# Ring slots on 256-byte boundaries, exponentials ahead of the gathered blocks, and a gather from two parts

## The chip, the core and the metric

The kernel runs on one core of a Trainium2 chip. A core has TensorE (PE, matrix products into PSUM), VectorE (DVE), ScalarE (ACT), GpSimd (POOL) and SyncE (SP), whose queue issues the large transfers here. The metric is the device time of one execution in microseconds; lower is better.

## What is computed

One encoder layer for 256 tokens of width 1024 in fp32. A front part (RMSNorm, input projection, a Mamba-2 style mixer, latent attention, gated merge, output projection) gives a residual stream; a mixture of experts follows, which reads 384 MiB of weights:

```
x = x + merged @ w_o
h2 = rms_norm(x, g_ffn).reshape(256, 1024)
logits = h2 @ w_router + b_router               # 32 experts
top_vals, top_idx = top_k(logits, 4); gates = softmax(top_vals)
# for each expert e, the tokens that chose it:
gu  = xb @ w_gate_up[e] + b_gate_up[e]          # 1024 -> 2048
act = min(glu, 7) * sigmoid(1.702 * glu) * (clip(lin, -7, 7) + 1)
y   = act @ w_down[e] + b_down[e]               # 1024 -> 1024
x  += segment_sum(y * gates)
```

## The kernel before

The order of every engine is written out by hand, with semaphores between the engines. 256 tokens are two tiles `t` of 128; the width is eight blocks `k` of 128 (`KD`). The front part keeps the same three steps per product: PE fills a PSUM bank, ACT or DVE empties it, `filled` and `emptied` count them.

**The weight ring.** Every weight of the experts is read once, in slots of 1 MiB: 128 partitions by 2048 floats (8192 bytes in one run per partition). There are 16 ring places: six in the tensor `raw`, which the front part uses too, and ten in `raw_more`, which lies where the front part's `arena` was. An expert takes 12 slots (8 of `w_gate_up`, 4 of `w_down`), so 384 slots in all. Ten slots are loaded before the last two pairs of products of the front part and six more as its last loads are used; these 16 stand ready when the experts begin. From slot 16 on, SP's queue waits on `w_free`, issues the load of one slot (`load_slot`, line 407), and goes on; PE counts `w_free` up when it has read a slot. So the 17th slot is asked for when PE has finished the first.

Where the tensors lie follows from the order of their declaration. In the program before, `raw` begins at byte 16512 of each partition, which is 128 past a multiple of 256, and `raw_more` at byte 89376, which is 32 past one; a slot's 8192 bytes are a multiple of 256, so all places of a tensor have the same offset.

**The gather.** Experts go in groups of four, 64 places each (`CAP`). For a group DVE builds a 0/1 matrix `pick` (256 tokens by 256 places, `place_tokens`, line 1079, and later `pick_tokens`). PE's `gather(k)` multiplies block `k` of the normalised tokens `x2n` by it: two fp32 matmuls (`t` = 0 and 1) with `x2n` as the stationary and `pick` as the moving operand of 256 columns. ACT's `gathered(k, G)` (line 719) copies the bank to `xT` with the gain `gffn`. There are two banks, so gather `k` waits for the copy of `k` - 2. The first group's gathers stand at the start of the experts: gathers 0, 1, 2, slot 6; 3, 4, slot 7; 5, 6, slot 8; 7, then two transposes of the softmax gates (line 1604), then slot 9 (`first_half_slot(0, -1, j)` for `j` in 6 to 9). The slot of `j` needs the copies of blocks 2(j - 6) and 2(j - 6) + 1; the transposes need `give_ready` 1 and the copy of the last block.

**The gates' softmax.** When both tiles have chosen their experts (`choose`, lines 1056 to 1068, `top_done`), ACT takes two exponentials (line 775), which stand after its eight `gathered` copies. DVE then divides, builds `gates` and a `give` matrix (lines 1105 to 1111) and raises `give_ready`.

GpSimd has nothing to do after the front part's mixer.

Of the kernel before, what the change touches and what calls it, by code (L numbers as in the profile page):

```python
# [14 lines left out]
F32 = mybir.dt.float32  # L15
F32R = mybir.dt.float32r
# [3 lines left out]
ALU = mybir.AluOpType  # L20
# [3 lines left out]
P = 128  # L24
D = 1024
TOKENS = 256
TT = TOKENS // P
KD = D // P
# [30 lines left out]
CAP = 64  # L59
PASSES = TOKENS // CAP  # L60
ARENA = 32964
GE = 4
# [58 lines left out]
def build(nc, x, w_in, w_q_up, w_kv_up, w_ssd_out, w_mla_out, w_o, w_router, w_gate_up, w_down,  # L121
# [4 lines left out]
    with ExitStack() as ctx:  # L126
        def sb(name, shape, dt=F32, where=ctx):
            return where.enter_context(nc.sbuf_tensor(name, shape, dt))

        def sem(name):  # L130
            return ctx.enter_context(nc.semaphore(name))


        raw = sb("raw", [P, RAW, SLOT])
        resid = sb("resid", [P, TT, D])
        gffn = sb("gffn", [P, KD])
# [100 lines left out]
        front.close()  # L237


        raw_more = sb("raw_more", [P, RING - RAW, SLOT])  # L240
        x2n = sb("x2n", [P, TT, D])
        x_ = sb("x_", [P, TT * D])
        give = sb("give", [P, GE, TT, P])
        pick = sb("pick", [P, TT, GE * CAP])
        mid = sb("mid", [P, 3 * 512])
        gu = sb("gu", [P, 4, 2, CAP])
        sg = sb("sg", [P, 4, CAP])
# [71 lines left out]
        x2_rt = sem("x2_rt")  # L319
        x2_inv = sem("x2_inv")  # L320
        x2n_done = sem("x2n_done")
        wr_scaled = sem("wr_scaled")
        top_done = sem("top_done")
        top_exp = sem("top_exp")
# [133 lines left out]
        def _(pool):  # L458
# [83 lines left out]
            for t in range(TT):  # L542
                xh = xs[:, t, :].rearrange("p (h n) -> p h n", h=HEADS)
                pool.tensor_tensor(xh, xh, vec16[:, 2, :].unsqueeze(2).to_broadcast([P, HEADS, HD]),
                                   ALU.mult).then_inc(xskip_done, 1)


        @block.scalar
        def _(act):
# [35 lines left out]
            for n in range(4):  # L585
                t, part = n % 2, n // 2
                src = product(act, f"lat{n}")
                a, cols = (0, CA) if part == 0 else (CA, CB_)
# [23 lines left out]
            for n in range(6):  # L612
                src = product(act, f"xbc{n}").rearrange("p (c t) -> p c t", c=2)
                act.activation(xbcp[:, 2 * n:2 * n + 2, CONV - 1:PADW], src, ACT.Copy).then_inc(emptied["act"], 1)

            for n in range(4):
                t, s = n % 2, n // 2
# [4 lines left out]
            for n in range(6):  # L622
                t, s = n % 2, n // 2
                act.activation(qb[:, t].rearrange("p h n -> p (h n)")[:, 512 * s:512 * s + 512],
                               product(act, f"qup{n}"), ACT.Copy).then_inc(emptied["act"], 1)
            for n in range(8):
                t, s = n % 2, n // 2
# [13 lines left out]
            for n in range(4):  # L641
                t, h = n % 2, n // 2
# [6 lines left out]
            for n in range(8):  # L649
                t = n // 4  # L650
                src = product(act, f"acumb{n}")
                if n >= 4:
                    act.wait_ge(filled, INDEX[f"ydiag{(n - 4) // 2}"] + 1)
                for hh in range(4):
                    h = 4 * (n % 4) + hh
                    ins = act.activation(lmat[:, n % 4, hh, :], src[:, P * hh:P * hh + P], ACT.Exp,
                                         bias=sp[:, 6, t, h:h + 1])
# [4 lines left out]
            for n in range(6):  # L662
                src = product(act, f"qT{n}").rearrange("p (h t) -> p h t", h=4)
                t, part = n % 2, n // 2
# [13 lines left out]
            for n in range(6):  # L678
                src = product(act, f"kT{n}").rearrange("p (h t) -> p h t", h=4)
                t, part = n % 2, n // 2  # L680
# [31 lines left out]
            for n in range(4):  # L712
                t, h = n % 2, n // 2
                src = product(act, f"mT{n}").rearrange("p (k t) -> p k t", k=4)
                act.activation(mT[:, 4 * h:4 * h + 4, P * t:P * t + P], src, ACT.Copy).then_inc(emptied["act"], 1)
            def gathered(k, G):

                act.wait_ge(x_filled, G * KD + k + 1)
                act.activation(xT[:, k, :, :].rearrange("p i s -> p (i s)"), px[k % 2][:, 0:GE * CAP],  # L719
                               ACT.Copy, scale=gffn[:, k:k + 1]).then_inc(x_out, 1)  # L720
# [47 lines left out]
            root(1)  # L768
            normalised(1)

            for k in range(KD):
                gathered(k, 0)
            act.wait_ge(top_done, 2)
            for t in range(TT):
                act.activation(tg[:, t, 0:4], top[:, t, 0:4], ACT.Exp, bias=tg[:, t, 4:5],
                               accum_out=tg[:, t, 5:6]).then_inc(top_exp, 1)
            act.wait_ge(g_filled, 1)
            act.activation(giveT[:, GE - 1, :], psm[:, 0:TOKENS], ACT.Copy).then_inc(g_out, 1)
            act.wait_ge(routed, 1)
# [432 lines left out]
        def _(pe):  # L1212
# [12 lines left out]
            for n in range(4):  # L1225
                t, h = n % 2, n // 2
                pe.wait_ge(xn_done, t + 1)
                o = begin(f"hT{n}")
                for k in range(4):
                    kk = 4 * h + k  # L1230
                    ins = pe.transpose(o[:, P * k:P * k + P], xn[:, t, P * kk:P * kk + P], ident[:, :])
# [18 lines left out]
            for part, width in ((0, CA), (1, CB_)):  # L1250
                for t in range(TT):
                    ins = tokens_product(f"lat{2 * part + t}", hT, t, (slot, slot + 1), 0, width)
                slot += 2

            for s in range(3):
                for half in range(2):
                    n = 2 * s + half
                    o = begin(f"xbc{n}")
                    for c in range(2):
                        for k in range(KD):  # L1260
                            sl = slot + k // 4
                            if c == 0:
                                landed(sl)
                            cc = P * (2 * half + c)
                            ins = pe.matmul(o[:, TOKENS * c:TOKENS * c + TOKENS], front_slot(sl)[:, k % 4, cc:cc + P],  # L1265
                                            hT[:, k, :], start=(k == 0), stop=(k == KD - 1))
                    ins.then_inc(filled, 1)
                slot += 2
            for s in range(2):
                for t in range(TT):  # L1270
                    ins = tokens_product(f"z{2 * s + t}", hT, t, (slot, slot + 1), 0, 512)
# [3 lines left out]
            for n in range(4):  # L1275
                t, part = n % 2, n // 2
                c0, kk = (HEADS, 3) if part == 0 else (CA, 2)
                o = begin(f"latT{n}")
                for k in range(kk):
                    ins = pe.transpose(o[:, P * k:P * k + P], lat[:, t, c0 + P * k:c0 + P * k + P], ident[:, :])  # L1280
# [3 lines left out]
            for s in range(3):  # L1284
                for t in range(TT):
                    ins = tokens_product(f"qup{2 * s + t}", latT[:, 0:3], t, (slot,), 0, 512)
                slot += 1
            for s in range(4):
                for t in range(TT):
                    ins = tokens_product(f"kvup{2 * s + t}", latT[:, 3:5], t, (slot,), 512 * (s % 2), 512)  # L1290
# [11 lines left out]
            for n in range(4):  # L1302
                t, h = n % 2, n // 2
                o = begin(f"xsT{n}")
                for k in range(4):
                    ins = pe.transpose(o[:, P * k:P * k + P], xc[:, 4 * h + k, P * t:P * t + P], ident[:, :])
                ins.then_inc(filled, 1)
            o = begin("btok")
            for g in range(GROUPS):
                ins = pe.transpose(o[:, P * g:P * g + P], xc[:, KD + g, 0:P], ident[:, :])  # L1310
            ins.then_inc(filled, 1)

            o = begin("cb")
            for t in range(TT):
                for g in range(GROUPS):
                    a = P * (2 * t + g)
                    ins = pe.matmul(o[:, a:a + P], xc[:, KD + g, P * t:P * t + P], xc[:, KD + GROUPS + g, P * t:P * t + P],
                                    start=True, stop=True)
# [3 lines left out]
            o = begin("acum")  # L1322
# [53 lines left out]
            for n in range(6):  # L1376
                t, part = n % 2, n // 2
                o = begin(f"qT{n}")
                for k in range(4):
                    src = qb[:, t, 4 * part + k, 0:NOPE] if part < 2 else qr[:, t, P * k:P * k + P]  # L1380
                    ins = pe.transpose(o[:, P * k:P * k + P], src, ident[:, :])
# [3 lines left out]
            for n in range(6):  # L1385
                t, part = n % 2, n // 2
                o = begin(f"kT{n}")
                for k in range(4):
                    src = kv[:, t, 4 * part + k, 0:NOPE] if part < 2 else kr[:, t, 2 * k:2 * k + 2, :].rearrange("p h n -> p (h n)")
                    ins = pe.transpose(o[:, P * k:P * k + P], src, ident[:, :])  # L1390
# [134 lines left out]
            def gather(k):  # L1525

                o = px[k % 2][:, 0:GE * CAP]
                for t in range(TT):
                    ins = pe.matmul(o, x2n[:, t, P * k:P * k + P], pick[:, t, :], start=(t == 0), stop=(t == TT - 1))  # L1529
                ins.then_inc(x_filled, 1)  # L1530

            def slot_landed(G, n):
# [55 lines left out]
                ins.then_inc(sc_filled, 1)  # L1588

            keep_busy(2)  # L1590
            pe.wait_ge(x2n_done, 2)
            pe.wait_ge(pick_ready, 2)
            gather(0)
            for j in range(6, 10):
                for k in range(2 * (j - 6) + 1, min(2 * (j - 6) + 3, KD)):
                    if k > 1:
                        pe.wait_ge(x_out, k - 1)
                    gather(k)
                if j == 9:

                    pe.wait_ge(give_ready, 1)
                    pe.wait_ge(x_out, KD)
                    for t in range(TT):
                        ins = pe.transpose(psm[:, P * t:P * t + P], give[:, GE - 1, t, :], ident[:, :])
                    ins.then_inc(g_filled, 1)
                first_half_slot(0, -1, j)
# [110 lines left out]
```

## Time and profile before

| | us |
|---|---|
| median of 3 runs | 1301.79 (1301.11 to 1302.73) |
| the profiled execution | 1299.74 |
| its span on the core | 1298.0 |
| PE busy in the span | 1221.3 (94%) |
| DVE, ACT, GpSimd busy | 370.2, 229.4, 53.0 |

The profile is of one execution; its time is 1.74 us more than its span, and 2.05 us below the median. Busy PE is no measure of the limit: matmuls overlap, and a matmul of fp32 is two records in the trace. Times in the views are microseconds from the span's start.

### The profile page before, as it was taken

Reading aid. Unit: us, or ns where it says so; the run is one execution under the profiler, and the core shown is the slowest. Engines: PE = TensorE matmul, PEld = TensorE weight load, DVE = VectorE, ACT = ScalarE, POOL = GpSimd, SP = SyncE. Lnnn points to the kernel's source line nnn. Section 1 sums busy time; section 2 is a strip of 40 time slices with the busy share of each in tenths; the row PEclk is TensorE's granted clock in tenths of the full one; section 3 lists DMA queues with packets and bytes.
Section 4 is the critical chain, followed back from the end, with each engine's and each line's share of the span. In section 5 each row is a group of like instructions: output and inputs, shape, how many; then the busy total and the mean of one; then the engine's idle time right before and its main releaser. Section 6 shows DMA issues by size and latency. Waiting matters only on the chain.

```text
span 1298.0 us, 14496 instructions
## 1 busy us (share of the span) xinstructions
PE 1221.3 (94%) x5145; PEld 493.3 (38%) x5145; DVE 370.2 (29%) x792; ACT 229.4 (18%) x472; POOL 53.0 (4%) x51
## 2 busy tenths in 40 slices
PE   7999989999989999999999999988999999999887
PEld 4854457554523343343233223322422332233222
DVE  1521754221232223322222221322222232223222
ACT  1213225211221121121112001110210121011011
POOL 1001750000000000000000000000000000000000
PEclk9999999999989999999999999999999999999999
DMA  8435330348379999999999999999999999999996
GB/s 280 167 133 186 106 129 10 121 172 346 130 273 421 421 419 421 421 421 422 421 422 420 421 421 422 420 422 420 422 420 422 421 421 421 422 422 421 420 421 288
DMA packets 78139, 444.86 MB, mean 343 GB/s; under 512 B 8800, under 2 KB 11232, under 8 KB 28960
## 3 DMA queue, kind: packets, MB, share of 16 engines
q1 hardware_dynamic: 75568, 443.64, 84.0%
q10 hardware_dynamic: 2544, 0.87, 0.3%
q8 instruction: 15, 0.25, 0.1%
q14 instruction: 12, 0.10, 0.0%
HBM read 443.44 MB, written 1.05 MB: 342 GB/s over the span
## 4 chain that ended last, share of the span: by engine, by line
PE 49%; DMA 24%; SPq 23%; issue 2%; DVE 2%; ACT 1%; DVEq 0%
SPq L407 22%; PE bank L1242 14%; PE bank L1542 12%; DMA raw<-in_w_down 10%; DMA raw_more<-in_w_gate_up 9%; PE bank L1564 6%; DMA raw<-in_w_gate_up 4%; PE bank L1265 3%; PE bank L1529 3%; PE bank L1470 2%; PE bank L1587 2%; PE bank L1573 1%; PE bank L1424 1%; PE bank L1354 1%; PE bank L1334 1%
## 5 line engine op out<-in xcount | busy, mean ns | idle before, releaser
L1542 PE MATMUL bank<-raw_more,x_ 128*64 128x512 f32 x1296 | 306.9, 604 | 16.9 <-DMA raw_more<-in_w_gate_up 16.8
L1242 PE MATMUL bank<-raw,arena 128*128 128x512 f32 (+2 forms) x452 | 187.7, 575 | 2.3 <-DVE arena L891 1.0
L1542 PE MATMUL bank<-raw,x_ 128*64 128x512 f32 x752 | 178.1, 603 | 8.2 <-DMA raw<-in_w_gate_up 8.2
L1542 PEld LDWEIGHTS bank<-raw_more,x_ 128*64 128x64 f32 x1296 | 83.0, 137 | 192.0 <-issue 132.9
L1564 PE MATMUL bank<-raw_more,mid 128*64 128x512 f32 x624 | 145.8, 599 | 8.6 <-DMA raw_more<-in_w_down 7.3
L1143 DVE TENSOR_TENSOR resid<-bank,resid 128x512 f32<-128x512 f32 x132 | 85.0, 686 | 208.3 <-PE bank L1587 208.3
L1242 PEld LDWEIGHTS bank<-raw,arena 128*128 128x128 f32 x452 | 85.3, 190 | 99.2 <-issue 89.0
L1564 PE MATMUL bank<-raw,mid 128*64 128x512 f32 x400 | 93.5, 600 | 12.1 <-DMA raw<-in_w_down 12.1
L1161 DVE TENSOR_TENSOR gu<-bank,bgu 128x512 f32<-128x512 f32 x64 | 44.3, 692 | 208.1 <-PE bank L1573 208.1
L730 ACT ACTIVATE sg<-gu 128x256 f32<-128x256 f32 x64 | 26.6, 415 | 393.9 <-DVE gu L1164 393.9
L1542 PEld LDWEIGHTS bank<-raw,x_ 128*64 128x64 f32 x752 | 46.9, 136 | 106.5 <-issue 80.3
L1134 DVE TENSOR_SCALAR give<-slot_no,posl,gatel 128x128 f32<-128x128 f32 x70 | 20.8, 343 | 231.2 <-PE bank L1580 231.2
L1564 PEld LDWEIGHTS bank<-raw_more,mid 128*64 128x64 f32 x624 | 41.1, 136 | 108.7 <-issue 85.2
L1587 PE MATMUL bank<-ysb,giveT 64*128 64x512 f32 x264 | 74.2, 640 | 1.0 <-ACT ysb L735 1.0
L726 ACT ACTIVATE mid<-bank 128x512 f32<-128x512 f32 x64 | 38.1, 596 | 202.7 <-PE bank L1542 163.8
L1529 PE MATMUL bank<-pick,x2n 128*128 128x256 f32 x256 | 63.8, 392 | 0.2 <-DVE pick L1079 0.2
L1529 PEld LDWEIGHTS bank<-pick,x2n 128*128 128x128 f32 x256 | 45.9, 189 | 30.7 <-issue 25.7
L1564 PEld LDWEIGHTS bank<-raw,mid 128*64 128x64 f32 x400 | 26.3, 136 | 76.8 <-issue 51.8
L719 ACT ACTIVATE x_<-bank,gffn 128x256 f32<-128x256 f32 x64 | 30.3, 473 | 94.1 <-PE bank L1529 94.1
L1573 PEld LDWEIGHTS bank<-ident,mid 128*128 128x128 f32 x256 | 27.4, 140 | 46.9 <-issue 45.4
L1265 PE MATMUL bank<-arena,raw 128*128 128x256 f32 x192 | 41.6, 379 | 0.0
L1573 PE MATMUL bank<-ident,mid 128*128 128x128 f32 x256 | 41.6, 285 | 0.0
(261 smaller groups left out, 707.4 us busy)
## 6 DMA issues: line engine op xcount, KB each, us to landing
raw_more<-in_w_gate_up SPq DMA_DIRECT2D x162, 1024.0 KB, 26.5
raw<-in_w_gate_up SPq DMA_DIRECT2D x94, 1024.0 KB, 26.8
raw_more<-in_w_down SPq DMA_DIRECT2D x78, 1024.0 KB, 26.5
raw<-in_w_down SPq DMA_DIRECT2D x50, 1024.0 KB, 26.8
raw<-in_w_in SPq DMA_DIRECT2D x18, 1024.0 KB, 5.7
raw<-in_w_ssd_out SPq DMA_DIRECT2D x4, 1024.0 KB, 6.2
raw<-in_w_mla_out SPq DMA_DIRECT2D x4, 1024.0 KB, 6.3
raw<-in_w_o SPq DMA_DIRECT2D x4, 1024.0 KB, 11.6
```

The lines of the kernel that those rows point to most:

```text
L407: sp_.dma_start(ring_slot(n), src).then_inc(raw_in[place(n)], 16)
L719: act.activation(xT[:, k, :, :].rearrange("p i s -> p (i s)"), px[k % 2][:, 0:GE * CAP], ACT.Copy, scale=gffn[:, k:k + 1]).then_inc(x_out, 1)
L726: act.activation(gusb[:, hf, :], pgu[hf], ACT.Copy).then_inc(gu_out, 1)
L1143: dve.tensor_tensor(resid[:, t, cols], psc[s] if bank_ is None else bank_, resid[:, t, cols], ALU.add).then_inc(y_added, 1)
L1161: dve.tensor_tensor(gu[:, :, :, :].rearrange("p c a s -> p (c a) s"), pst.rearrange("p (c s) -> p c s", c=8), bias, ALU.add).then_inc(t_re ...
L1242: ins = pe.matmul(o[:, 0:width], src[:, k, P * t:P * t + P], front_slot(s)[:, kk, c0:c0 + width], start=(k == 0), stop=(k == total - 1))
L1265: ins = pe.matmul(o[:, TOKENS * c:TOKENS * c + TOKENS], front_slot(sl)[:, k % 4, cc:cc + P], hT[:, k, :], start=(k == 0), stop=(k == KD - 1))
L1529: ins = pe.matmul(o, x2n[:, t, P * k:P * k + P], pick[:, t, :], start=(t == 0), stop=(t == TT - 1))
L1542: ins = pe.matmul(pgu[hf][CAP * part:CAP * part + CAP, :], xT[:, k, i, :], w[:, a:a + 512], start=(k == 0), stop=(k == KD - 1))
L1564: ins = pe.matmul(psy[CAP * s:CAP * s + CAP, :], actT[:, k, :], w[:, a:a + 512], start=(k == 0), stop=(k == KD - 1))
L1573: ins = pe.transpose(pst[:, P * c:P * c + P], gusb[:, hf, P * c:P * c + P], ident[:, :])
L1587: ins = pe.matmul(to[s], giveT[rows, of, P * t:P * t + P], ysb[rows, :], start=True, stop=True)
```

## The change

Three edits, all in the part where the experts begin, and one in where the ring lies:

- `pad` declares filler tensors, so that `raw` begins at byte 16640 and `raw_more` at byte 89600, both multiples of 256. Every tensor behind them moves with them.
- ACT's wait for `top_done` and its two exponentials stand ahead of the eight `gathered` copies of the first group.
- GpSimd writes two tensors of type float32r: `xhi`, a rounded copy of `x2n`, and `xlo`, which is `x2n` minus `xhi`, in eight instructions of 128x512. `pick` becomes float32r. `gather(k)` is now four matmuls, two from `xhi` and two from `xlo`, into the same bank. PE waits for three of the four `xlo` parts before gather 0, and for the fourth before gather 4. All 64 gathers of the kernel use this form.

```diff
+        def pad(name):
+            here = -(-nc.sbuf_base // 32) * 32
+            if here % 256:
+                sb(name, [P, (256 - here % 256) // 4])
+        pad("pad_raw")
         raw = sb("raw", [P, RAW, SLOT])
...
+        pad("pad_more")
         raw_more = sb("raw_more", [P, RING - RAW, SLOT])
+        xhi = sb("xhi", [P, TT, D], F32R)
+        xlo = sb("xlo", [P, TT, D], F32R)
...
-        pick = sb("pick", [P, TT, GE * CAP])
+        pick = sb("pick", [P, TT, GE * CAP], F32R)
...
+            for t in range(TT):
+                pool.wait_ge(x2n_done, t + 1)
+                for s in range(2):
+                    cols = slice(512 * s, 512 * s + 512)
+                    pool.tensor_copy(xhi[:, t, cols], x2n[:, t, cols]).then_inc(x2_high, 1)
+                    pool.wait_ge(x2_high, 2 * t + s + 1)
+                    pool.tensor_tensor(xlo[:, t, cols], x2n[:, t, cols], xhi[:, t, cols].bitcast(F32),
+                                       ALU.subtract).then_inc(x2_split, 1)
...
+            act.wait_ge(top_done, 2)
+            for t in range(TT):
+                act.activation(tg[:, t, 0:4], top[:, t, 0:4], ACT.Exp, bias=tg[:, t, 4:5],
+                               accum_out=tg[:, t, 5:6]).then_inc(top_exp, 1)
             for k in range(KD):
                 gathered(k, 0)
-            act.wait_ge(top_done, 2)
-            for t in range(TT):
-                act.activation(tg[:, t, 0:4], top[:, t, 0:4], ACT.Exp, bias=tg[:, t, 4:5],
-                               accum_out=tg[:, t, 5:6]).then_inc(top_exp, 1)
...
-                for t in range(TT):
-                    ins = pe.matmul(o, x2n[:, t, P * k:P * k + P], pick[:, t, :], start=(t == 0), stop=(t == TT - 1))
+                for part, src in enumerate((xhi, xlo)):
+                    for t in range(TT):
+                        ins = pe.matmul(o, src[:, t, P * k:P * k + P], pick[:, t, :],
+                                        start=(part == 0 and t == 0), stop=(part == 1 and t == TT - 1))
...
-            pe.wait_ge(x2n_done, 2)
+            pe.wait_ge(x2_split, TT + 1)
             pe.wait_ge(pick_ready, 2)
             gather(0)
...
+                    if k == 4:
+                        pe.wait_ge(x2_split, 2 * TT)
                     gather(k)
```

ScalarE's instructions at the start of the experts, before (`x_` is the tensor behind `xT`, `tg` holds the exponentials, `give` and `giveT` the gates; the table load belongs to the exponential):

```order
L757 ACTIVATE x2n<-resid,stat 128x1024 [waits x2_inv]
L719 ACTIVATE x_<-bank,gffn 128x256 [waits x_filled] x8
L775 ACT_TABLE_LOAD
L775 ACTIVATE tg<-top,tg 128x4 [waits top_done]
L775 ACTIVATE tg<-top,tg 128x4
L778 ACTIVATE giveT<-bank 128x256 [waits g_filled]
```

The same place of the changed program:

```order
L778 ACTIVATE x2n<-resid,stat 128x1024 [waits x2_inv]
L794 ACT_TABLE_LOAD
L794 ACTIVATE tg<-top,tg 128x4 [waits top_done]
L794 ACTIVATE tg<-top,tg 128x4
L740 ACTIVATE x_<-bank,gffn 128x256 [waits x_filled] x8
L799 ACTIVATE giveT<-bank 128x256 [waits g_filled]
```

The table load and both exponentials moved from behind the eight copies to ahead of them.

TensorE at the same place, before, from gather 0 to the matmuls of the first slot (64 partitions by 512):

```order
L1529 MATMUL bank<-pick,x2n 128x256 [waits pick_ready,x2n_done]
L1529 MATMUL bank<-pick,x2n 128x256 x3
L1529 MATMUL bank<-pick,x2n 128x256 [waits x_out]
L1529 MATMUL bank<-pick,x2n 128x256
L1542 MATMUL bank<-raw_more,x_ 64x512 [waits x_out,raw_in6]
```

And of the changed program:

```order
L1551 MATMUL bank<-pick,xhi 128x256 [waits pick_ready,x2_split]
L1551 MATMUL bank<-pick,xhi 128x256
L1551 MATMUL bank<-pick,xlo 128x256 x2
L1551 MATMUL bank<-pick,xhi 128x256 x2
L1551 MATMUL bank<-pick,xlo 128x256 x2
L1551 MATMUL bank<-pick,xhi 128x256 [waits x_out]
L1551 MATMUL bank<-pick,xhi 128x256
L1551 MATMUL bank<-pick,xlo 128x256 x2
L1565 MATMUL bank<-raw_more,x_ 64x512 [waits x_out,raw_in6]
```

Each gather has four matmuls in place of two, and the first one waits for GpSimd's `x2_split` in place of ScalarE's `x2n_done`.

GpSimd's last rows in the changed program (before, its program ends with the row of `vec`):

```order
L556 TENSOR_TENSOR arena<-arena,vec 128x1024 x2
L563 CAST xhi<-x2n 128x512 [waits x2n_done]
L565 TENSOR_TENSOR xlo<-x2n,xhi 128x512 [waits x2_high]
L563 CAST xhi<-x2n 128x512
L565 TENSOR_TENSOR xlo<-x2n,xhi 128x512 [waits x2_high]
L563 CAST xhi<-x2n 128x512 [waits x2n_done]
L565 TENSOR_TENSOR xlo<-x2n,xhi 128x512 [waits x2_high]
L563 CAST xhi<-x2n 128x512
L565 TENSOR_TENSOR xlo<-x2n,xhi 128x512 [waits x2_high]
```

Eight instructions were added, in pairs of which the second waits for the first.

## Rows read from the trace of the kernel before

**Rows 1.** The page: span, and GB/s moved in 40 slices of it.

```profile
span 1298.0 us, 14496 instructions
GB/s 280 167 133 186 106 129 10 121 172 346 130 273 421 421 419 421 421 421 422 421 422 420 421 421 422 420 422 420 422 420 422 421 421 421 422 422 421 420 421 288
```

**Rows 2.** Windows of the experts' part: stretch and length, each engine's busy time (records), PE clock, DMA share, GB/s.

```profile
389.00:590.00 201.00, 201.00 (x914) 71.41 (x912) 54.97 (x125) 31.92 (x63) 0.00 (x0) 1.00 1.01 421
590.00:1150.00 560.00, 524.49 (x2294) 169.98 (x2295) 142.33 (x321) 81.11 (x158) 0.00 (x0) 1.00 1.01 421
1150.00:1280.00 130.00, 119.82 (x524) 39.02 (x524) 31.99 (x73) 18.39 (x37) 0.00 (x0) 1.00 1.01 421
```

**Rows 3.** Timeline of SP's queue: start, length, slot loads issued.

```profile
356.04 8.28 SPq L407 DMA_DIRECT2D raw_more<-in_w_gate_up  x3
373.65 0.34 SPq L407 DMA_DIRECT2D raw_more<-in_w_gate_up  x1
```

**Rows 4.** The chain that ended last, 345 to 380 us: start, length, what.

```profile
351.13 2.83 PE bank L1529 x12
353.96 1.87 PE bank L1542 x8
355.82 1.92 PE bank L1529 x8
...
364.51 0.47 ACT x_ L719
365.00 1.28 ACT L775
366.29 0.68 ACT tg L775 x4
...
369.15 0.69 PE bank L1604 x2
369.84 3.61 PE bank L1542 x8
```

**Rows 5.** Windows around that stretch, columns as in Rows 2.

```profile
364.00:369.00 5.00, 0.47 (x3) 0.07 (x1) 1.75 (x6) 2.43 (x6) 0.00 (x0) 0.84 0.63 211
369.00:375.00 6.00, 5.85 (x16) 1.78 (x18) 4.18 (x20) 3.15 (x6) 0.00 (x0) 0.56 0.09 11
```

**Rows 6.** Timeline of ACT and DVE ahead of gather 0.

```profile
347.54 1.15 ACT L757 ACTIVATE x2n<-resid,stat 128x1024 f32<-128x1024 f32 x1 [0.65 <-DVE stat L1051]
348.75 0.28 DVE L1065 TENSOR_TENSOR give<-iota_e,topf 128x128 f32<-128x128 f32 x1
350.56 0.42 DVE L1079 TENSOR_TENSOR pick<-slot_no,pos 128x256 f32<-128x256 f32 x1
```

**Rows 7.** The chain, 240 to 244 us: a bf16 matmul of 128, then of 256 columns.

```profile
241.33 0.16 PE bank L1425
...
242.60 0.21 PE bank L1425
```

**Rows 8.** GpSimd's instruction groups by form: busy, mean ns of one, idle before.

```profile
L505 POOL TENSOR_TENSOR arena<-arena 128x1024 f32<-128x1024 f32 x2 | 3.8, 1892 | 7.7 <-ACT arena L628 6.3 <-DVE qkstat L899 1.4
L468 POOL MEMSET ysb<- 128x512 f32 x1 | 0.5, 524 | 0.3 <-POOLq L1707 0.3
```

**Rows 9.** Timeline of GpSimd and DVE side by side in the front part.

```profile
149.82 1.33 POOL L519 TENSOR_TENSOR arena<-arena,gk 128x512 f32<-128x512 f32 x1
149.95 1.49 DVE L917 TENSOR_TENSOR arena<-arena,trig 128x256 f32<-128x256 f32 x1
...
151.35 0.94 DVE L918 TENSOR_TENSOR arena<-arena,trig 128x256 f32<-128x256 f32 x1
152.33 0.83 DVE L920 TENSOR_TENSOR arena<-arena 128x256 f32<-128x256 f32 x1
```

**Rows 10.** DMA issues of the page: count, KB each, median us to landing.

```profile
raw_more<-in_w_gate_up SPq DMA_DIRECT2D x162, 1024.0 KB, 26.5
raw<-in_w_gate_up SPq DMA_DIRECT2D x94, 1024.0 KB, 26.8
```

**Rows 11.** Window of the front part with loads in runs of 2048 bytes.

```profile
50.00:70.00 20.00, 20.00 (x94) 17.60 (x94) 10.29 (x23) 1.80 (x3) 0.00 (x0) 1.00 0.48 173
```

More of the change, by code:

```diff
@@ L321, in build @@
         x2n_done = sem("x2n_done")
+        x2_high = sem("x2_high")
+        x2_split = sem("x2_split")
         wr_scaled = sem("wr_scaled")
@@ L769, in _ @@
             normalised(1)
-            for k in range(KD):
-                gathered(k, 0)
             act.wait_ge(top_done, 2)
@@ L776, in _ @@
                                accum_out=tg[:, t, 5:6]).then_inc(top_exp, 1)
+            for k in range(KD):
+                gathered(k, 0)
             act.wait_ge(g_filled, 1)
```

## The prediction

> **What bounds the kernel now.** I read the page's slices first. From the thirteenth slice to the last but one the core takes in 419 to 422 GB/s without a break [rows 1], and the windows over that stretch say the same with the DMA share full: 1.01 at 421 GB/s from 389 to 1280 us, while PE is busy all of the time at first and 94% of it later, 524 of 560 us [rows 2]. So the experts are a transfer stream with compute at its heels. One slot of 1.0486 MB takes 1.0486 / 421 = 2.49 us. The chain of waits names PE in the first 200 us of the stream and SP's queue and DMA later; both are only readings of a stream that never stops, and PE work there is worth nothing while PE stays ahead.
>
> The end is thus set by when the stream starts without a gap, by how many slots are left, and by the time of one. The queue's timeline shows the start: slot loads go out at 356.04 and two more within 8.28, each on PE's release of a slot, and the next only at 373.65 [rows 3]. The first three, 2.49 us of transfer each and some 4 us apart, leave gaps. From 373.65 on PE frees slots faster than the stream fills them (a slot's matmuls take 1.87 us [rows 4]), and the stream is full. Slots left then: 384 - 16 - 3 = 365, and 373.65 + 365 x 2.49 = 1282.5, which is where the windows show it end (full to 1280, and 288 GB/s in the last slice [rows 1, 2]). What lies behind the last slot is PE's last half expert, the scatter and the store, which the change does not touch. **Every microsecond by which the fourth release comes earlier is one off the kernel.**
>
> Why is the fourth release so late? The chain from 351 us [rows 4]: three gathers 2.83, slot 1.87, two gathers 1.92 and so on to the last copy of ScalarE at 364.51 to 364.98. Then the table load, 1.28 us, and two exponentials, 0.68, then DVE's chain of softmax and `give`, and PE's transposes only at 369.15. PE does 0.47 us of work between 364 and 369. Behind that idle stretch the granted clock is 0.56 of full [rows 5], that is mostly the lower level, 1.2 GHz, and slot 9 takes 3.61 us where slot 6 takes 1.87 [rows 4]. It ends at 373.45, and SP's issue follows at 373.65.
>
> **The change part by part.**
>
> *Exponentials ahead.* ScalarE finishes the second normalised tile at 348.69, and its first copy can't start before gather 0 has run, at 351.13 plus about 1 us [rows 4, 6]. The load and the exponentials, 1.96 us together, go from 348.8 to 350.8 (`top_done` 2 comes just ahead of DVE's instruction at 348.75): hidden, with 1 us to spare; without that cover they would delay copy 0, and so slot 6, by the overhang. DVE's softmax chain of 2.1 us (367.0 to 369.1) then runs right behind its `routed` chain, some 10 us before PE wants it. PE's transposes now wait only for the copy of block 7, at 364.98 plus 0.1 us: 365.1 instead of 369.15, 4.05 us. With the idle stretch gone the clock should stay up, and slot 9 takes 1.87: another 1.74, and 0.07 on the transposes. Together 5.9 us.
>
> *Four float32r matmuls for two fp32.* No row has this type. Now a gather costs 2.83 / 3 or 1.92 / 2, 0.95 us, all spacing included, so one matmul of 256 columns 0.48. The nearest cheap rows are bf16: 0.16 for 128 columns and 0.21 for 256 [rows 7], so 0.05 per 128 columns, 0.10 for 256 back to back, and 0.21 with whatever switching costs in that place. The ends for a gather are 0.40 and 0.84 if float32r runs as bf16 does, and 1.9 (four times 0.48) if it runs as fp32. A value that has to be split in two to keep its digits goes through with fewer of them at a time, as bf16 does, so I take its end, though no row shows it: 0.5 plus 0.1 of spacing, 0.6, so 0.35 less per gather and 2.8 for the eight; 0.3 is given back because gather 2 then waits for ScalarE's copy of block 0 (0.47 us [rows 4] plus hand-overs, where gathers 0 and 1 no longer cover it). 2.5 us. The other 56 gathers lie under the full stream and are worth nothing.
>
> *GpSimd's split and the new wait.* Tile 0's four instructions come while PE is still busy with the output projection, and nobody waits. Behind tile 1 (348.7) PE needs one cast and one subtraction of 128x512. A GpSimd subtraction: half of the 1.89 us for 1024 columns, 0.95; the cast between 0.52, as the memset of that size [rows 8], and 0.95. So `x2_split` 3 is there between 350.3 and 350.8, just ahead of `pick` at 350.98 [rows 6]: hidden, by a little. What costs is the neighbourhood: in the front part DVE's two-input instructions end with GpSimd's, as if they had waited it out (GpSimd 149.82 to 151.15, DVE 149.95 to 151.44; the same form takes 0.83 or 0.94 elsewhere [rows 9]). Two DVE instructions with two SBUF inputs stand on the path to gather 0, at 348.75 and 350.56 [rows 6], and would meet the casts of tile 1. Bounds: nothing, if a cast doesn't block, and about 3.3 if everything on DVE's 2.2 us of path is put in line behind 1.5 to 2 us of GpSimd work and a further cast. I take 0.8. The Trainium skill (GPSIMD Engine Reference, section Key points) says that GpSimd shares its SBUF interfaces with VectorE, with contention for DVE instructions with two SBUF inputs; the rows at 150 us agree.
>
> *The 256-byte boundaries.* This touches the 2.49 us, times 365. Before, `raw` is 128 bytes off and `raw_more` 32, and both have nearly the same time to landing, 26.8 and 26.5 us [rows 10], with no dip in the slices as places take turns [rows 1]. So the size of the offset plays little part; "off or not" could. An 8192-byte row that starts off a boundary touches 33 blocks of 256 bytes instead of 32. If a block had a fixed price, a slot would fall by 2.49 / 33 = 0.075 us, 27.5 us over 365. Against it: rows of 2048 bytes touch 9 instead of 8. They run at 173 / 0.48 = 360 GB/s [rows 11], 16 x 2048 / 360 = 91 ns per row and queue, and 8192-byte rows at 421 / 1.01 = 417, or 314 ns. If blocks alone set the time the two would be 9 to 33; they are 9 to 31.1. A straight line through both gives 0.0363 ns per byte and 16.7 ns per row, so a price per byte and one per row fit better; part of the price per row might still be the odd block. I take zero for the sum and keep 27.5 as a rival. The Trainium skill (DMA: Bandwidth & Descriptors, How a descriptor splits into AXI transactions) holds that a descriptor that does not start on a 256-byte boundary pays in its first transaction for bytes it doesn't use; by its counting a row at offset 128 would cost 4 beats more in 256 and one at offset 32 one more, over six and ten places 0.8%, and the sum would be some 7 us lower.
>
> **Sum.** Fourth release: 373.45 - 5.9 - 2.5 + 0.8 = 365.8, or 7.6 us earlier. The stream and what follows move with it: span 1298.0 to 1290.4, profiled 1299.74 to 1292.1, and against the median, which is 2.05 above the profiled one, 1301.79 - 7.6 = **1294.2 us**. PE stays ahead of the stream: twelve slots take the stream 29.9 us, and of these PE is busy for at most 524.49 / 560, 28.0 us [rows 2].
>
> **The rivals.**
>
> *A: alignment pays.* With a fixed price per block a slot takes 2.41 us: 1294.2 - 27.5 = 1266.7. PE's 28.0 us per expert against 28.9 would still leave it ahead. Against it stands the straight line. 0.10. A smaller form: what is paid is the part of a block ahead of the row, so that `raw` costs about 1% more than `raw_more`. The times to landing, 26.8 and 26.5, differ by 1.1% in that direction, though each spans some ten slots of both tensors. Half of 1% or somewhat more, over 909 us, is some 7 us: 1287. 0.05. This is the form that the skill's section on the split of descriptors would give.
>
> *B: the gather gets no cheaper.* If four matmuls at 0.21 and spacing come to 0.95, the exponentials and GpSimd remain: 1301.79 - 5.9 + 0.8 = 1296.7. With DVE held up at the upper bound of 3.3 it is 1299.2, no change that can be told. For it: the only 256-column row that isn't fp32 is 0.21. 0.12.
>
> *C: slower.* float32r at fp32's pace, 4 x 0.48 = 1.92 us per gather: eight gathers cost 8 x 0.97 = 7.8 more, against 5.9 less 0.8 won: + 2.7, or 1304.5. It decides from 0.48 us per matmul on; every 0.1 above is 3.2 more. Under the full stream a group of four experts would then need 7.8 us more of PE, where its slack is 4 x 1.9 at least, so that nothing is added there. For it: no row shows float32r at all. 0.07.
>
> *D: the fourth release moves less*, because the clock is down anyway or something else is late in the idle stretch's place (DVE's gates for the next transposes): then 2 to 5 of the 7.6 go, 1297 to 1300. 0.04.
>
> **How the numbers follow.** The forecast's own case has 0.62; with the price of a gather between 0.5 and 0.84 and of DVE's hold between 0 and 2.5 it gives 1292.5 to 1297.5. The range, 1284 to 1301, takes in A's smaller form below (1287, and 3 less for the unknown terms), and B and D above; it leaves out A and C, 0.17 together. A measurement of this kernel can tell about 0.2%, 2.6 us, from no change. Faster by more: the own case 0.62, A 0.15 in both forms, B 0.09 and D 0.01, together 0.87. Within: B 0.03, D 0.03 and C 0.02, together 0.08. Slower: the rest of C, 0.05.
>
> **What would show it.** In the changed profile: the table load at about 348.8; PE's gap before the gate transposes under 1 us, and slot 9 in 1.9 us with the clock at 1.00; the gathers of line 1551 at about 0.12 us per record, and no second record per matmul; SP's fourth issue of the experts at about 366; 421 GB/s as before, up to an end some 8 us earlier. A rate above 425 means A. Records of the gather at 0.2 or more mean B or C. GpSimd's third subtraction ending after 351.5, or DVE's line of `pick` after it, means that the hold was larger than I took. I am wrong if the fourth release moves and the end doesn't, since then the stream wasn't the bound.

## The result

| | median, us | runs |
|---|---|---|
| before | 1302.15 (1301.11 to 1302.73) | 4 |
| changed | 1280.76 (1279.54 to 1282.19) | 4 |

The ratio is 0.9837, with a 95% interval of 0.982 to 0.9854: 21.4 us faster, where 7.6 were forecast. The measured time lies below the whole range, which began at 1284. The profiled execution took 1281.98 us, 1.2 above this median; that of the kernel before lay 2.4 below its own.

The page of the changed kernel, span and GB/s in 40 slices, against [rows 1]:

```profile
span 1280.3 us, 14505 instructions
GB/s 270 148 168 167 132 132 1 67 137 423 129 293 426 427 426 428 428 427 428 427 428 428 427 428 427 427 428 427 428 428 427 428 427 428 428 427 428 427 427 296
```

Its windows of the experts' part, against [rows 2] (stretch and length, busy time of PE, weight load, DVE, ACT and GpSimd with their records, PE clock, DMA share, GB/s):

```profile
389.00:590.00 201.00, 201.00 (x940) 69.56 (x937) 56.83 (x129) 34.85 (x67) 0.00 (x0) 1.00 1.01 427
590.00:1150.00 560.00, 521.83 (x2330) 164.95 (x2328) 142.04 (x320) 82.78 (x162) 0.00 (x0) 1.00 1.01 428
```

And its DMA issues, against [rows 10] (count, KB each, median us to landing):

```profile
raw_more<-in_w_gate_up SPq DMA_DIRECT2D x162, 1024.0 KB, 26.0
raw<-in_w_gate_up SPq DMA_DIRECT2D x94, 1024.0 KB, 26.3
```

The stream is still unbroken and its DMA share still full, but it runs at 427 to 428 GB/s instead of 421. A slot takes 1.0486 / 427.5 = 2.453 us instead of 2.491, and both tensors land half a microsecond earlier. Over 365 slots that is 13.8 us, and it is what the forecast did not have.

The other part is the fourth release. SP's queue in the changed kernel, against [rows 3]:

```profile
360.01 9.94 SPq L419 DMA_DIRECT2D raw_more<-in_w_gate_up  x4
```

Here the fourth of the four issues ends the row, at 369.95; before, it ended at 373.65 + 0.34 = 373.99, so it comes 4.0 us earlier. 4.0 + 13.8 = 17.8, and the spans differ by 1298.0 - 1280.3 = 17.7. So the account closes. But 4.0 is not 7.6. The chain that ended last shows why (start, length, what), against [rows 4]:

```profile
344.43 0.26 DVE lg L1077
...
345.25 1.10 DVE topf L1083
...
347.45 0.80 DVE pickedb L1089
348.25 0.60 DVE resid L1062
...
355.92 0.72 PE bank L1551 x4
...
359.79 1.14 PE bank L1551 x8
360.93 1.87 PE bank L1565 x8
...
366.52 0.48 ACT x_ L740
...
367.14 0.41 PE bank L1629 x2
367.55 1.87 PE bank L1565 x8
```

The idle stretch ahead of PE's transposes is gone and slot 9 takes 1.87 us, yet it ends at 369.42 where 365.8 was forecast, because everything ahead of it came later in this profile. A point that both kernels share gives the measure: the start of PE's product for tile 1's last part of the residual. Before, then changed (timeline: start, length, engine, line, operation, operands):

```profile
340.56 3.68 PE L1470 MATMUL bank<-raw,arena 128*128 128x512 f32 x8
```

```profile
344.16 3.68 PE L1491 MATMUL bank<-raw,arena 128*128 128x512 f32 x8
```

From that point to the end of slot 9 it was 373.45 - 340.56 = 32.9 us before and is 369.42 - 344.16 = 25.3 now: 7.6 us less, as forecast. The 3.6 us by which the point itself moved lie in the front part, where the change does nothing. The largest piece is one stretch of PE near its start, in the chain before:

```profile
12.88 19.63 PE bank L1242 x64
```

and in the chain of the changed kernel, with a second one at 233 us (6.92 before, at 231.21):

```profile
12.93 21.77 PE bank L1263 x64
...
233.78 7.96 PE bank L1263 x16
```

The same 64 pieces take 2.1 us more, with a granted clock of 1.00 in both profiles, and the 16 take 1.0 more; there, from 228 to 245 us, the clock is 0.90 where it is 1.00 before. In the profiles of the experiments the shared point lies anywhere from 340.49 to 344.52, and at 343.78 in one that has none of GpSimd's work. What sets it was not isolated; it is no part of the 7.6 us. The medians needn't carry it: 7.6 + 13.8 = 21.4 is just their difference, and the two profiled executions lie 2.4 below and 1.2 above their medians, 3.6 together, as much as the point moved. That the timed executions had the front part alike is thus likely, but no trace of them shows it.

### The profile page after: what moved, and what is told of

Its sections match the earlier page's. It is cut to its first block, busy times and chain, and to the rows that moved or that the text cites. A ratio compares the mean times of both kernels' runs of the same rounds, so it can differ in the third digit from the quotient of the medians.

```text
span 1280.3 us, 14505 instructions
## 1 busy us (share of the span) xinstructions
PE 1205.0 (94%) x5145; PEld 479.3 (37%) x5145; DVE 372.2 (29%) x792; ACT 229.6 (18%) x472; POOL 60.8 (5%) x59
## 3 DMA queue, kind: packets, MB, share of 16 engines
HBM read 443.44 MB, written 1.05 MB: 347 GB/s over the span
## 4 chain that ended last, share of the span: by engine, by line
PE 52%; SPq 25%; DMA 18%; issue 2%; DVE 2%; ACT 0%; DVEq 0%
SPq L419 25%; PE bank L1263 15%; PE bank L1565 14%; DMA raw_more<-in_w_gate_up 13%; PE bank L1587 6%; DMA raw<-in_w_gate_up 4%; PE bank L1286 3%; PE bank L1551 2%; PE bank L1610 2%; PE bank L1491 2%; PE bank L1596 1%; PE bank L1445 1%; PE bank L1375 1%; PE bank L1355 1%; PE bank L1444 0%
## 5 line engine op out<-in xcount | busy, mean ns | idle before, releaser
L1565 PE MATMUL bank<-raw_more,x_ 128*64 128x512 f32 x1296 | 307.9, 602 | 19.4 <-DMA raw_more<-in_w_gate_up 17.7
L1263 PE MATMUL bank<-raw,arena 128*128 128x512 f32 (+2 forms) x452 | 190.9, 583 | 2.3 <-DVE arena L912 1.0
L1610 PEld LDWEIGHTS bank<-ysb,giveT 64*128 64x128 f32 x264 | 20.0, 184 | 49.4 <-issue 48.5
L1286 PEld LDWEIGHTS bank<-arena,raw 128*128 128x128 f32 x192 | 36.5, 190 | 5.1
```

What stands on the lines that cost most here:

```text
L1263: ins = pe.matmul(o[:, 0:width], src[:, k, P * t:P * t + P], front_slot(s)[:, kk, c0:c0 + width], start=(k == 0), stop=(k == total - 1))
L1565: ins = pe.matmul(pgu[hf][CAP * part:CAP * part + CAP, :], xT[:, k, i, :], w[:, a:a + 512], start=(k == 0), stop=(k == KD - 1))
L1610: ins = pe.matmul(to[s], giveT[rows, of, P * t:P * t + P], ysb[rows, :], start=True, stop=True)
```

## The experiments

Each kernel that was timed in rounds has its ratio to the kernel before, run on the same chip. "From the shared point" is the time from that product's start to the end of slot 9: 32.9 us before, 25.3 changed.

### The boundaries alone, the rest alone

`e1_pads_only` is the kernel before with the two fillers; `e2_no_pads` is the changed kernel without them.

```diff
+        pad("pad_raw")
         raw = sb("raw", [P, RAW, SLOT])
...
+        pad("pad_more")
         raw_more = sb("raw_more", [P, RING - RAW, SLOT])
```

> The kernel before with the two filler tensors alone. Theory T (the boundary alone made the stream faster): the full stream runs at 427 to 428 GB/s, a slot takes 2.453 us, 365 slots save 14 to 15 us, so 1287 to 1288. Rival (the rate rose because of something else in the change, the lighter gathers or the moved tensors): 421 GB/s and 1302.

Measured: 1287.3 us against 1301.02, ratio 0.9893 (0.987 to 0.9915): 13.7 us faster. Its later window:

```profile
590.00:1150.00 560.00, 533.38 (x2343) 176.16 (x2344) 144.36 (x326) 83.70 (x162) 0.00 (x0) 1.00 1.01 428
```

> The changed kernel without the filler tensors, so raw is again 128 bytes off and raw_more 32. Theory T: 421 GB/s, and the time is that of my forecast's own case, 1294 to 1296. Rival: 427 GB/s and 1281.

Measured: 1293.75 us, ratio 0.9939 (0.992 to 0.9958): 7.3 us faster. The forecast's sum had 7.6, and 1294.2, and this is the kernel for which it holds. Its later window:

```profile
590.00:1150.00 560.00, 512.69 (x2276) 160.30 (x2277) 138.85 (x314) 80.05 (x156) 0.00 (x0) 1.00 1.01 421
```

From the shared point to slot 9's end it takes 25.3 us, as the changed kernel does. The rate goes with the fillers and with nothing else: 421 without them, 427 to 428 with them, whatever PE and ScalarE do. The two parts also add up, 13.7 + 7.3 = 21.0 of 21.4 us. PE is busy for 533 of 560 us in the first and 513 in the second, and the one with the busier PE streams faster. So the rate isn't compute's. The rival of both expectations, a rate that comes from the rest of the change, is out.

### The exponentials alone, the gather alone

```diff
+            act.wait_ge(top_done, 2)
+            ...
             for k in range(KD):
                 gathered(k, 0)
-            act.wait_ge(top_done, 2)
-            ...
```

> The kernel before with ScalarE's two exponentials ahead of the copies, nothing else. By my prediction's terms: PE's idle stretch of 4 us and the half clock behind it go, 5.9 us, so 1296. Rival (the clock stays down or another wait takes the place): 1298 to 1300.

Measured: 1296.95 us, ratio 0.9959 (0.9943 to 0.9976), 4.1 us by the medians and 3.1 to 7.4 by the ratio's interval. The profile's span fell by 5.8, to 1292.2, and here the front part ran as before. The chain at its place:

```profile
364.42 0.48 ACT x_ L719
364.91 0.14 issue
365.04 0.41 PE bank L1604 x2
365.45 1.87 PE bank L1542 x8
```

Against [rows 4] the table load, the exponentials and the wait behind them are gone, the transposes stand 0.14 us behind the last copy, and slot 9 ends at 367.32 instead of 373.45: 6.1 us, for 5.9 worked out. The clock from 345 to 375 us is 1.00 where it was 0.89.

The gather alone takes both lists of GpSimd and TensorE from the changed kernel, without fillers, and leaves ScalarE's order as it was:

```diff
+                for part, src in enumerate((xhi, xlo)):
+                    for t in range(TT):
+                        ins = pe.matmul(o, src[:, t, P * k:P * k + P], pick[:, t, :], ...)
...
             for k in range(KD):
                 gathered(k, 0)
             act.wait_ge(top_done, 2)
```

> The kernel before with GpSimd's split and the float32r gather, exponentials left behind the copies, no filler tensors. Gathers 2.5 us shorter, GpSimd's hold on VectorE 0.8 to 3 longer, and the idle stretch stays: by the prediction's terms 1300.5. Rival (the hold, with a clock that drops behind it, eats all of it): 1302 to 1304.

Measured: 1299.84 us, ratio 0.9987 (0.9975 to 0.9999): 1.2 us. In its chain the gathers cost 0.72 for one and 1.14 for two, as in the changed kernel, and the exponentials stand where they stood before:

```profile
355.63 0.71 PE bank L1543 x4
...
366.72 1.28 ACT L788
...
370.87 0.69 PE bank L1621 x2
371.56 3.61 PE bank L1557 x7
```

From the shared point to slot 9's end it takes 31.3 us, 1.6 less than before; the sum had 2.5 - 0.8 = 1.7. From gather 0 to the end of slot 9 it is 375.17 - 355.63 = 19.5 us where it was 373.45 - 351.13 = 22.3: 2.8 us less, of which 1.2 are given back ahead of gather 0, by what feeds it.

### What size of offset costs

Four kernels are the changed one with other offsets past a multiple of 256, in the form `pad(name, off)`. They had one run each beside a kernel before of 1303.07, so their windows decide, not their times.

```diff
-        def pad(name):
+        def pad(name, off=0):
             here = -(-nc.sbuf_base // 32) * 32
-            if here % 256:
-                sb(name, [P, (256 - here % 256) // 4])
+            more = (off - here) % 256
+            if more:
+                sb(name, [P, more // 4])
```

> The changed kernel with both ring tensors 128 bytes off a 256-byte boundary. Theory B (what counts is whether a row starts on a boundary, an odd 33rd block): 421 to 422 GB/s in the full stream. Rival P (what is paid is the part of the block ahead of the row, 128 of 8192 bytes, 1.6%): 421 too. This run is the common point.

> The changed kernel with both ring tensors 32 bytes off a boundary. Theory B: 421 to 422 GB/s, as at 128. Rival P: 32 of 8192 bytes, 0.4%, so 426.

> The changed kernel with both ring tensors 192 bytes off a boundary. Theory B: 421 to 422 GB/s. Rival P: 192 of 8192 bytes, 2.3%, so 418.

> The changed kernel with raw on a boundary and raw_more 128 bytes off. Theory B: six of sixteen places at the fast rate, ten at the slow one, so about 424 GB/s on the mean, and faster stretches where raw's turn comes. Rival (one tensor off spoils or cures all): 421 or 427.

| `raw`, `raw_more` past a multiple | GB/s in the two windows | us |
|---|---|---|
| 0, 0 (changed) | 427, 428 | 1280.76 |
| 0, 128 | 425, 426 | 1286.35 |
| 128, 32 (without fillers) | 421, 421 | 1293.75 |
| 128, 128 | 421, 422 | 1294.3 |
| 192, 192 | 421, 422 | 1291.42 |
| 32, 32 | 420, 420 | 1293.07 |

The later window of the kernel with both at 32:

```profile
590.00:1150.00 560.00, 511.96 (x2273) 159.96 (x2270) 138.74 (x313) 79.66 (x156) 0.00 (x0) 1.00 1.01 420
```

On or off the boundary is what counts, at 6 to 7 GB/s. How far off hardly does, and the smallest offset is, if anything, the dearest. A price for the part of a block ahead of the row would have put 32 near the top and 192 at the bottom. That refutes the smaller form of rival A. It bears out what the prediction read from the nearly equal times to landing: the size plays little part. Since both tensors of the kernel before were off, those times could say nothing for or against the boundary itself.

The mixed kernel, with `raw`'s six places on the boundary and `raw_more`'s ten 128 past it:

```profile
590.00:1150.00 560.00, 518.34 (x2308) 162.86 (x2304) 140.76 (x318) 81.36 (x159) 0.00 (x0) 1.00 1.01 426
```

If every slot had the rate of its own place, 6 x 2.453 and 10 x 2.491 us would give 423.4 GB/s. It is 425 and 426, as if 10 to 12 of the 16 places were the fast kind. The rate does rise and fall with the ring: the GB/s of windows of 2 us from 560 to 1140 us, averaged over eight parts of its turn of 39.4 us, are 426 to 428 in five parts and 422 to 424 in three, where the changed kernel has 426 to 429 in all of them and the one with both at 128 has 421 to 422. The fast stretch is longer than the turn of `raw`'s six places, 14.7 us; why isn't settled.

### What GpSimd holds up

The changed kernel's timeline, GpSimd beside DVE, at tile 0:

```profile
344.35 0.61 POOL L563 CAST xhi<-x2n 128x512 fp32r<-128x512 f32 x1 [154.46 <-ACT x2n L778]
345.04 1.26 POOL L565 TENSOR_TENSOR xlo<-x2n,xhi 128x512 fp32r<-128x512 f32 x1
345.25 1.09 DVE L1083 CAST topf<-topi 128x8 f32<-128x8 uint32 x1
...
346.44 0.57 DVE L1086 TENSOR_TENSOR give<-iota_e,topf 128x128 f32<-128x128 f32 x1
...
346.94 1.27 POOL L565 TENSOR_TENSOR xlo<-x2n,xhi 128x512 fp32r<-128x512 f32 x1
347.04 0.38 DVE L1088 TENSOR_REDUCE picked<-give 128x32 f32<-128x128 f32 x1
347.45 0.80 DVE L1089 CAST pickedb<-picked 128x32 bf16<-128x32 f32 x1
...
348.16 0.68 DVE L1062 TENSOR_TENSOR resid<-bank,resid 128x512 f32<-128x512 f32 x1
...
351.25 3.24 PE L1515 MATMUL bank<-arena 128*128 128x256 f32 x8
...
354.95 0.35 DVE L1099 TENSOR_SCALAR pos<-picked 128x32 f32<-128x32 f32 x1
```

The same DVE rows before:

```profile
341.64 0.17 DVE L1062 CAST topf<-topi 128x8 f32<-128x8 uint32 x1
...
342.65 0.18 DVE L1068 CAST pickedb<-picked 128x32 bf16<-128x32 f32 x1
...
344.27 0.69 DVE L1041 TENSOR_TENSOR resid<-bank,resid 128x512 f32<-128x512 f32 x1 [1.44 <-PE bank L1470]
```

A cast of eight columns, 0.17 us of work, ends within 0.05 us of GpSimd's subtraction, at 346.34 against 346.30; the next one ends at 348.25 against 348.21. `give` between them, with two inputs in SBUF, takes 0.57 where it takes 0.28 before. The product that the residual waits for runs from 344.16 for 3.68 us, to 347.84, but DVE is free for it only at 348.16, 0.3 us late. PE waits 1.05 us there where it waited 0.79 before. Behind that, its eight matmuls of line 1515 take 3.24 us instead of 1.97: the granted clock is 0.63 from 351 to 354 us and 0.70 from 354 to 356, mostly the lower of its two levels, where it is 1.00 in that work before. These and four more of the same line are PE's last pieces ahead of gather 0 in the chain above. The reduction in between, 0.38 us both times, isn't held.

Four kernels ask what this is worth. `e9_late_split` lets GpSimd start only when DVE has emptied the last part of the residual; `e11_split_yields` also puts GpSimd's last pair behind `pick`:

```diff
             for t in range(TT):
                 pool.wait_ge(x2n_done, t + 1)
+                if t == 0:
+                    pool.wait_ge(emptied["dve"], ORDINAL["wo3"] + 1)
                 for s in range(2):
                     cols = slice(512 * s, 512 * s + 512)
+                    if t == 1 and s == 1:               # e11 only
+                        pool.wait_ge(pick_ready, 2)
```

`e10_split_unused` has the fillers, the exponentials ahead and GpSimd's eight instructions, but TensorE gathers from `x2n` in fp32 as before; `e12_pads_exps` is the same without GpSimd's instructions.

> The changed kernel, with GpSimd's first pair waiting until VectorE has added the last residual, so that tile 0's split no longer runs beside VectorE's first choice of experts. Theory H (VectorE is held while GpSimd works, the last residual comes 1.5 us late and PE's clock falls in the wait): the residual is on time, gather 0 starts 1.5 to 2.5 us earlier against the residual product's end, 1279 us where the changed kernel has 1281. Rival (the hold behind tile 1 is what costs, or nothing does): same time as the changed kernel.

> The kernel before with filler tensors, early exponentials and GpSimd's eight instructions, whose result nobody reads: the gather stays fp32 (the output is right). Against e12 (the same without GpSimd's work) it prices the hold alone. Theory H: 1.5 to 2.5 us slower than e12. Rival: no difference.

> As e9, and GpSimd's last pair (needed from gather 4 on) also waits until VectorE has written pick for both tiles. Theory H: VectorE's pick instruction before gather 0 is free again, another 0.3 to 0.5 us, so 1278.5; gather 4 must not wait. Rival (gather 4 then waits for GpSimd): 0.5 to 1 us slower than e9.

> The kernel before with the filler tensors and the early exponentials, without split and float32r gather. If the terms add up: 1301 to 1302 less 14.6 for the stream's rate and 4 to 5.9 for the exponentials, 1281.5 to 1283. The gather's net worth is then this less the changed kernel, 1 to 2 us. Rival (the lighter gather is worth nothing once GpSimd's hold is paid): equal to the changed kernel or faster.

| | us (runs) | ratio | shared point to gather 0 | to slot 9's end |
|---|---|---|---|---|
| changed | 1280.76 (4) | 0.982 to 0.9854 | 11.76 | 25.26 |
| late split | 1280.11 (5) | 0.9817 to 0.985 | 11.88 | 25.41 |
| split yields | 1281.48 (5) | 0.9827 to 0.9858 | 11.55 | 25.05 |
| fillers, exponentials | 1283.66 (4) | 0.9838 to 0.9873 | 10.56 | 26.84 |
| the same, split unused | 1284.67 (5) | 0.9844 to 0.9888 | 11.53 | 27.81 |

The last two rows give the price of GpSimd's work by itself: 1.0 us to slot 9's end. The medians differ by as much, but their intervals overlap almost wholly, so it is the traces that show it; 1.5 to 2.5 were expected. What separates the last row from the changed kernel is the gather itself: 27.81 - 25.26 = 2.55 us in the trace, and 3.9 in the medians, whose intervals overlap a little. Gather and split together are worth 26.84 - 25.26 = 1.6 us in the trace, where 1 to 2 were expected, and 2.9 in the medians.

The fall of the clock in the changed kernel doesn't follow from PE's wait of 1.05 us alone, and the price of GpSimd's work doesn't hang on it. In `e10_split_unused` and in the kernels with both offsets at 32 or at 192 the residual is as late and PE waits as long, but the clock stays at 1.00 and the eight matmuls take 1.97 us. There the price comes later, at tile 1 (`e10_split_unused`):

```profile
354.52 0.54 DVE L1100 TENSOR_SCALAR pos<-picked 128x32 f32<-128x32 f32 x1
...
355.09 0.76 DVE L1101 TENSOR_TENSOR pick<-slot_no,pos 128x256 f32<-128x256 f32 x1
```

These two take 0.18 and 0.42 where nothing holds them, so 0.7 us more, and gather 0 starts 11.5 us behind the shared point, against 11.8 in the changed kernel with its low clock, where they took 0.35 and 0.42. What decides whether the clock falls stays open.

The late split's expectation, gather 0 earlier by 1.5 to 2.5 us, was missed: it comes 11.88 us behind the shared point, against 11.76, and both late kernels have the time of the changed one. Letting the split wait takes the hold away from the residual, and it stands at tile 1, as in `e10_split_unused`. In the late split's timeline the residual is as quick as before, and these are tile 1's rows:

```profile
354.16 1.26 POOL L567 TENSOR_TENSOR xlo<-x2n,xhi 128x512 fp32r<-128x512 f32 x1
354.93 0.54 DVE L1101 TENSOR_SCALAR pos<-picked 128x32 f32<-128x32 f32 x1
355.37 0.61 POOL L565 CAST xhi<-x2n 128x512 fp32r<-128x512 f32 x1
355.50 0.76 DVE L1102 TENSOR_TENSOR pick<-slot_no,pos 128x256 fp32r<-128x256 f32 x1
```

`pos` takes 0.54 where it takes 0.18 before, and `pick` 0.76 instead of 0.42. With the last pair behind `pick` (`e11_split_yields`) that row is 0.42 again:

```profile
355.19 0.42 DVE L1104 TENSOR_TENSOR pick<-slot_no,pos 128x256 fp32r<-128x256 f32 x1
```

and gather 0 comes 0.3 us earlier than in the late split, which the time can't show. So moving the split doesn't beat the changed kernel; its eight instructions have 7.9 us of work to lay into 11 us in which DVE is on the path nearly throughout.

## Why the forecast was wrong, step by step

**The stream as the bound, and the fourth release: right.** Rate and release add up to 17.8 us, and the span fell by 17.7.

**The exponentials, 5.9: right.** 6.1 in the trace of the kernel that has only them. Its medians show 4.1, and the interval of its ratio, 3.1 to 7.4 us, is wide, so that part is shown by the trace better than by the time.

**The gather, 2.5: right.** It is 2.8 from gather 0 to the end of slot 9, in `e4_gather_only` against the kernel before. A gather has four records, 0.72 us for the first ones and 1.14 for a pair, 0.57 each, where 0.6 was taken; no second record per matmul. Rivals B and C fall: 0.95 and 1.92 would be needed.

**GpSimd's hold, 0.8: small, with the wrong place.** It is 1.2 from the shared point to gather 0 (11.8 against 10.6), a fall of the clock included, and 1.0 by `e10_split_unused`, without one. GpSimd's own instructions in the changed kernel, by form (busy, mean ns of one, idle before), against [rows 8]:

```profile
L565 POOL TENSOR_TENSOR xlo<-x2n,xhi 128x512 fp32r<-128x512 f32 x4 | 5.3, 1336 | 0.3
L563 POOL CAST xhi<-x2n 128x512 fp32r<-128x512 f32 x4 | 2.6, 644 | 158.9 <-ACT x2n L778 158.9
```

The subtraction costs 1.34 us and not 0.95. "Tile 0's four instructions come while PE is still busy with the output projection, and nobody waits" is wrong: those are the ones that held DVE's casts, and with them the last part of the residual. I had looked only for DVE instructions with two inputs. The Trainium skill (GPSIMD Engine Reference, section Key points) names a second kind beside them, instructions in a 2-port perf mode. The Trainium skill (VectorE: DVE Perf Modes, section Mode 2×_2P — use both read ports for one tensor) counts `tensor_copy` and `tensor_scalar` of SBUF operands among these. The trace agrees: the two casts and `pos`, a TENSOR_SCALAR of 128x32, were held, and the reduction of 0.38 was not.

**The boundaries, 0: wrong, by 13.8 us, and this is the step that failed** ("I take zero for the sum and keep 27.5 as a rival"). Rival A named the boundary, with a chance of 0.10 and 0.05, and both of its sizes were off: 27.5 by a price for every block, 7 by a price for the bytes ahead of the row; the runs gave half of the first and twice the second. The reason against it was the straight line through rows of 2048 and 8192 bytes, with its 16.7 ns for each row. It can't say what the 16.7 ns is made of, since both kinds of row were loaded into places off a boundary. No row of an aligned load stood beside them, and the times to landing, from two tensors that were both off, couldn't help. I wrote that part of it might be the odd block and then took none. An 8192-byte row went from 16 x 8192 x 1.01 / 421 = 314.4 ns to 309.7 at 427.5 GB/s: 4.8 of the 16.7 ns were the boundary's. What the forecast should have drawn from its own rows is a term between 0 and 16.7 ns a row, and 365 slots of 8 rows for each of the 16 queues make every nanosecond 2.9 us. The Trainium skill (DMA: Bandwidth & Descriptors, How a descriptor splits into AXI transactions) has a descriptor that starts off a 256-byte boundary pay for the bytes ahead of its start. It states this for what is read, and here the side that is written was moved; that being off costs something, the runs bear out. Counted in its beats of 32 bytes, an offset of 32 would be a quarter as dear as one of 128; that the runs don't bear out, 420 GB/s against 421 and 422. What in the chip makes such a row dearer stays open.

Without the fillers the kernel takes 1293.75 us, 7.3 less than the kernel before beside it, so the rest of the sum, 7.6, stood.

## What to carry to other kernels

Where a kernel is one unbroken stream, a term that multiplies with the number of rows is to be bounded from both sides before anything else, and never set to nothing on rows that all share the same fault: compare with a place that lacks it, or measure one. Put large load targets on multiples of 256 bytes; here the filler cost bytes of SBUF and nothing that a run shows. And before giving GpSimd work beside a chain of small DVE instructions, count its casts and its scalar operations on many columns too: the cast of 0.17 us took 1.09, to the end of GpSimd's instruction.

## What was not expected of the hardware

- Loads of 8192-byte rows into places that start off a multiple of 256 bytes run at 420 to 422 GB/s, on it at 427 to 428, with DMA share 1.01 in both. `raw` on it begins at byte 16640, which is no multiple of 512. With six of 16 places on it they run at 425 to 426, more than their share.
- A DVE cast of 128x8 took 1.09 us instead of 0.17 beside a GpSimd subtraction, and one of 128x32 took 0.80 instead of 0.18.
- GpSimd is held as well: its last subtraction of 128x512 took 1.55 us beside DVE's work instead of 1.26.
- Four float32r matmuls of 256 columns, two from each part, take 0.57 us where a gather's two of fp32 take 0.96.
- PE's first 64 pieces took 19.63 us in one profile and 21.77 in another, with the same instructions and a granted clock of 1.00 in both.
